# The last residual join of a two-layer decoder: three of eight block pairs move from VectorE to GpSimd

## The diff under test

GpSimd, after the loop over the layers, does pairs 3 and 4 of the first half and pair 4 of the second. VectorE keeps two pairs of the first half and three of the second; it joins one pair of the first half, then does the gate products of the last two blocks, and joins its second pair between them. The sync engine's stores go out in a new order.

```diff
@@ sync engine
-            for h in range(2):
-                for j in range(KT // 2):
-                    sy.wait_ge(xn_ready.sem, xn_ready.at(DEPTH - 1, (6 + h) * KT + 2 * j + 2))
+            n = xn_ready.at(DEPTH - 1, 6 * KT)
+            for h, j, ready, count in ((0, 0, xn_ready, n + 2), (0, 1, xn_ready, n + 4), (0, 2, xp_ready, 1),
+                                       (0, 3, xp_ready, 2), (1, 0, xn_ready, n + 6), (1, 1, xn_ready, n + 8),
+                                       (1, 3, xp_ready, 3), (1, 2, xn_ready, n + 10)):
+                    sy.wait_ge(ready.sem, count)
                     sy.dma_start(O["x"][:, 2 * j:2 * j + 2, h], x[:, 2 * j:2 * j + 2, h]).then_inc(x_stored.sem, 16)
@@ vector engine
                 def last_join(h, js):
 
+                    own, n = (2, 3)[h], 6 * KT + 4 * h
...
                         if j == 0:
                             scaled(0)
-                        if j < KT // 2 - 1:
+                        if j < own - 1:
                             scaled(j + 1)
-                        ve.wait_ge(yn_ready.sem, yn_ready.at(L, (6 + h) * KT + 2 * j + 2))
+                        ve.wait_ge(yn_ready.sem, yn_ready.at(L, n + 2 * j + 2))
...
-                    last_join(0, range(2))
+                    last_join(0, [0])
                     half_gated(KT - 2, 1)
                     half_gate(KT - 1, 1)
-                    last_join(0, [2])
+                    last_join(0, [1])
                     half_gated(KT - 1, 1)
                     add_square(L, 3, KT - 2, 1)
-                    last_join(0, [3])
-                    last_join(1, range(KT // 2))
+                    last_join(1, range(3))
@@ gpsimd, after the layers
+            L = DEPTH - 1
+            for n, (h, j) in enumerate(((0, 2), (0, 3), (1, 3))):
+                pair = lambda v: v[:, 2 * j:2 * j + 2, h]
+                po.wait_ge(r1_ready.sem, r1_ready.at(L, 6 + h + 1))
+                po.wait_ge(yg_ready.sem, ple_count(2 * j + 1, h))
+                po.tensor_tensor(pair(y_z), pair(y_z), r1[:, h:h + 1].to_broadcast([P, 2, HALF]), ALU.mult) \
+                  .then_inc(yp_ready.sem, 1)
+                po.wait_ge(yp_ready.sem, n + 1)
+                po.tensor_tensor(pair(x), pair(x), pair(y_z), ALU.add).then_inc(xp_ready.sem, 1)
```

More of the change, by code:

```diff
@@ L357, in build @@
         yn_ready = signal("normed_y_ready", 8 * KT)
+        yp_ready = signal("normed_y_ready_pool", 3)
         xn_ready = signal("x_ready", 8 * KT)
+        xp_ready = signal("x_ready_pool", 3)
         sx_ready = signal("x_square_ready", 8 * KT)
```

## What the kernel has to compute

```python
gate = jax.nn.sigmoid(_rms(x, w['g_ple_pre']) @ w['w_ple_gate'])
x = x + _rms(gate * (pe.astype(x.dtype) @ w['w_ple_proj']), w['g_ple_post'])
```

## The kernel as it stood

| what | value |
|---|---|
| median of 3 runs | 2401.77 us |
| the profiled execution's own time | 2397.87 us |
| its span in the trace | 2396.1 us |
| PE (TensorE matmul) busy | 2335.8 us, 97% |
| DVE (VectorE) busy | 1166.1 us, 49% |
| ACT (ScalarE) busy | 842.1 us, 35% |
| POOL (GpSimd) busy | 55.1 us, 2% |
| store of one pair, issue to landing | 272.0 KB, 2.2 us |

### Its profile

The page is one execution under the profiler, slowest core; times in us unless marked ns, Lnnn a source line. Parts: engine busy times, 40 slices in busy tenths (PEclk is TensorE's granted clock), DMA queues, the critical chain, the costliest instruction groups (busy, mean ns, idle before and its releaser), DMA issues. The chain is left out here.

```text
span 2396.1 us, 43002 instructions
## 1 busy us (share of the span) xinstructions
PE 2335.8 (97%) x18858; PEld 2248.1 (94%) x18858; DVE 1166.1 (49%) x1903; ACT 842.1 (35%) x1365; POOL 55.1 (2%) x78
## 2 busy tenths in 40 slices
PE   8999999999999999999999999999999999999997
PEld 8999999998679999999999999999886799999997
DVE  5333434776557333334763333356756563333346
ACT  5222223442445222323552222244425442222245
POOL 0000000021000000000000000000300000000000
PEclk9999999999999999999999999999999999999999
DMA  4222233221752222332222222323218322223321
GB/s 168 88 88 88 93 98 90 89 73 58 290 182 87 88 88 88 97 97 89 86 80 88 88 88 89 97 81 98 86 43 347 135 84 86 87 86 106 95 82 64
DMA packets 77801, 247.54 MB, mean 103 GB/s; under 512 B 14424, under 2 KB 21856, under 8 KB 77664
## 3 DMA queue, kind: packets, MB, share of 16 engines
q1 hardware_dynamic: 76304, 244.39, 31.7%
q10 hardware_dynamic: 1360, 1.20, 0.1%
HBM read 238.68 MB, written 6.88 MB: 102 GB/s over the span
## 5 line engine op out<-in xcount | busy, mean ns | idle before, releaser
L1194 ACT CAST wh<-raw 128x1024 fp32r<-128x1024 f32 (+2 forms) x362 | 372.1, 1029 | 1025.2 <-PE psum L572 928.7
L572 PE MATMUL psum<-xh,wh 128*128 128x272 f32 x3440 | 722.1, 291 | 4.8 <-DVE wl L1653 1.5
L572 PE MATMUL psum<-xh,wl 128*128 128x272 f32 x3440 | 713.8, 289 | 0.0
L572 PE MATMUL psum<-xl,wh 128*128 128x272 f32 x3440 | 711.6, 288 | 0.0
L1653 DVE TENSOR_TENSOR wl<-raw,wh 128x1024 fp32r<-128x1024 f32 (+2 forms) x362 | 434.8, 1202 | 281.0 <-ACT wh L1194 280.2
L572 PEld LDWEIGHTS psum<-xh,wh 128*128 128x128 f32 x3440 | 543.4, 189 | 10.4 <-issue 5.7
L572 PEld LDWEIGHTS psum<-xl,wh 128*128 128x128 f32 x3440 | 542.8, 189 | 0.0
L572 PEld LDWEIGHTS psum<-xh,wl 128*128 128x128 f32 x3440 | 539.2, 190 | 0.0
L572 PE MATMUL psum<-hh,wl 128*128 128x272 f32 x1232 | 255.0, 288 | 0.0
L572 PE MATMUL psum<-hh,wh 128*128 128x272 f32 x1232 | 254.7, 288 | 0.0
L572 PE MATMUL psum<-hl,wh 128*128 128x272 f32 x1232 | 254.0, 288 | 0.0
(11 more groups left out here) (303 smaller groups left out, 2194.1 us busy)
## 6 DMA issues: line engine op xcount, KB each, us to landing
raw<-in_weights SPq DMA_DIRECT2D x338, 512.0 KB, 3.5
kv<-in_kc SPq DMA_DIRECT2D x32, 672.0 KB, 8.9
kv<-in_vc SPq DMA_DIRECT2D x32, 672.0 KB, 6.5
raw<-in_weights SPq DMA_DIRECT2D x16, 320.0 KB, 4.8
raw<-in_weights SPq DMA_DIRECT2D x8, 384.0 KB, 6.0
x<-in_x SPq DMA_DIRECT2D x4, 544.0 KB, 7.3
out_x<-x SPq DMA_DIRECT2D x8, 272.0 KB, 2.2
out_v<-z SPq DMA_DIRECT2D x2, 816.0 KB, 4.1
```

The costliest lines, as they stand in the source:

```text
L572: ins = pe.matmul(T(t)[:, h, :], w, r[:, h, :], start=first and n == 0, stop=last and n == 2)
L1194: act.copy(wh[:, G % RING, 0:n], raw_of(G)[:, 0:n]).then_inc(hi.sem, 1)
```

## Timing with the edit

Run time stayed within half a per cent, up by 0.17%.

The changed kernel took 2405.33 us, the median of 19 runs (2399.34 to 2408.04); the kernel before, run beside it, 2400.97 us, the median of 19 (2397.24 to 2403.62). The ratio is 1.0017, 95% interval 1.0011 to 1.0023: slower by 4 us, where 2.4 us faster was forecast.

The account below looks back on a forecast made before the run. Only the last 17 us could change, a chain from the last gate product through VectorE's second-half join to a store. Gains of 1.3 + 1.3 less 0.2 us give 2.4 us: 2399.4 us predicted, between 2397.2 and 2402.0.

Parts of the forecast that it names:

- GpSimd's operations were costed as if VectorE went on at its own pace: Last 17 us: GpSimd's third pair ends near 2389.8, ahead of VectorE at about 2390.8, so GpSimd adds no time.
- The join of the second half: VectorE's work after the second half's r1: six operations instead of eight, 1.3 us gained, ending at about 2390.8.
- The order of VectorE's work: Ahead of the last gate product: one scale and one add leave its way, so the second half's join starts 1.3 us earlier.
- GpSimd's own time: GpSimd's tensor-tensor over 544 elements: 1.35 us on 128 partitions, an estimate taken from 4 partitions.
- The strongest way to a slower end: GpSimd's six operations at 3 us and more while VectorE reads the same memory: end near 2398, time about 2407 us.
- The stores: After the last add: 2.75 us of store before and after; four stores within 2 us may queue, costing some 0.2 us.

## Afterwards

### Why the forecast was wrong

The main cause: VectorE's operations with both inputs in SBUF (the on-chip memory that holds the activations) and GpSimd's tensor-tensor operations did not run at the same time. One waited until the other's whole instruction was done: an add of VectorE's that takes 0.72 us took 1.85 us beside GpSimd, and each of five such waits lengthened the path to the end by 1.15 us. With the six GpSimd operations cut to one element each, and all else of the change in place, the kernel took 2398.26 us (0.9992 of before); with six operations that read and whose results nobody uses added to the kernel before, 2406.19 us (1.0026); with six that only write (memsets), 2399.07 us (0.9998).

**GpSimd's operations were costed as if VectorE went on at its own pace.** That step failed. The forecast compared GpSimd's finish with VectorE's and found it early enough; it never added GpSimd's time to VectorE's. In the changed kernel VectorE was held six times, once by each GpSimd operation: three times ahead of the last gate product (VectorE's scaling of it out of PSUM), once behind it, and twice in the second half. From r1, the reciprocal root, of the first half to the start of the last gate product was forecast as about 2.3 us. It was 2.36 us with GpSimd's operations shrunk to one element, and 2.36 us with the new order alone and no GpSimd work, and 5.80 in the changed kernel: 3.44 us more, 1.15 us a turn. The join of the second half was forecast at 6 operations of 0.64 us, about 3.98 us with the hand-over, and took 6.30: 2.32 us more, 1.16 us a turn. That is 5.8 us against a forecast gain of 2.4. The sixth hold, 0.78 us in an add, was all but hidden: the path went by ScalarE's table load there, and the hold cost 0.15 us, since the sums of the squares began later.

The Trainium skill, SBUF — State Buffer, Who interferes with whom, says that a VectorE instruction with two SBUF inputs contends with a GpSimd instruction that reads SBUF and not with one that only writes. The same page of the Trainium skill, under SBUF: two separate sides, says that whichever of the two starts first gets the pair of memory ports that they share for the whole instruction, and that the other fully blocks. The traces agree: an add of 0.72 us took 1.85 us beside GpSimd's tensor-tensor, VectorE's rows of 544 elements end 0.58 us after GpSimd's, and memsets on GpSimd left VectorE's 721 ns as they were. In the changed kernel a gate product with one input in PSUM took its 0.43 us in the middle of a GpSimd add, one row of this kind.

**The order of VectorE's work was judged rightly.** Moving the last gate products ahead was forecast to gain 1.3 us. With that part alone the gate product started 2.36 us after r1 instead of 3.63, and the kernel took 2398.23 us, 0.9988 (0.9979 to 0.9998). Inside the whole change this gain shows only as a smaller loss, and only in the traces: GpSimd's pairs without the new order took 22.66 us from r1 to the end, against 21.37. In time they took 2406.18 us, 1.0031 (1.0018 to 1.0043), which isn't clear of the whole change.

**GpSimd's own time was right.** The estimate of 1.35 us for 544 elements on 128 partitions, taken from 4 partitions, met 1.33 us for the one operation that had its turn at once.

**The strongest way to a slower end named the right place and the wrong mechanism.** It had GpSimd's operations at 3 us and more while VectorE reads the same memory, with the end of the kernel waiting for GpSimd, and so a time of about 2407 us. GpSimd was done in time (its last add ended at 2396.89, VectorE's at 2400.01), in rows of at most 1.95 us; it was VectorE that waited. That 2407 lies near the measured 2405.33 is luck. It is luck, too, that the ratio of 1.0017 lies within 0.2% of before, the outcome that was given a chance of 0.93: a small gain was meant, and a small loss came.

**The stores were costed too low.** 0.2 us was forecast for the queueing of four stores that fall close together. The tail from the last add to the end grew from 2.75 to 3.59 us, by 0.84. It is 3.56 to 3.59 us in all three kernels with the new order of stores, the one with the shrunken GpSimd operations included, and 2.74 to 2.76 us in the kernels with the old one: GpSimd's pair, ready early, waits in the queue behind a later one of VectorE's, and three stores run back to back at the end. That this position in the queue is the cause is read from the DMA view; no run moved that store alone.

**The clock was not in the sum.** In the profiled execution the stretch from the last square to the second half's r1, with TensorE's sums over the partitions in it, took 0.89 us longer: 0.74 us since the granted clock had fallen to 0.50 (1.2 GHz) while TensorE waited 6.3 us for its inputs, and the 0.15 us of the late start. How much of the 0.74 belongs to the change stays open, for the clock had also fallen to 0.50 after a wait of 2.7 us, in the kernel with the new order alone, and was still at 1.00 (2.4 GHz) when the sums began after a wait of 4.0 us, in the kernel before.

In sum: 5.76 us of waiting turns, 0.15 of the late start, 0.74 of clock and 0.64 of stores (0.84 less the 0.2 that was foreseen) are 7.29 us, which is, but for rounding, the way from the forecast's -2.4 to the +4.93 us of the two traces. The timed runs show a smaller loss, 4.4 us between the medians.

### What to carry to other kernels

Before work is moved from VectorE to an idle GpSimd, look at where the inputs lie. Here VectorE's operations had both in SBUF and GpSimd's read SBUF, and their times added up: an operation that takes VectorE 0.64 us took GpSimd 1.33 us and held VectorE for 1.15 us, so that handing it over made the stretch longer, however idle GpSimd had been. GpSimd's memsets, which only write, ran side by side with VectorE (six of them, 0.9998 of before), and so did, in one row, a VectorE operation with one input from PSUM. And the first remedy to try for a late operation on the critical path is its place in its own engine's order: that alone gained 2.3 us between the medians (0.5 to 5.0 by the interval), where the whole change was to bring 2.4.

### What the runs showed that was not expected

- The turns alternated even where VectorE had its next operation ready: GpSimd's waiting one went first each time, so the slow neighbour cost a wait at every operation (two scales in 3.66 us instead of 1.36), not one wait in all.
- A wait of this kind showed neither as idle time nor with a releaser. It lay inside the row: the same add is 0.72 us or 1.85 us long. A group whose mean grows while its shape stays (the scales: 720 ns before, 1292 ns with six spare GpSimd operations that read) is the sign.
- A GpSimd operation of one element took between 0.19 and 0.78 us in the kernel with the shrunken operations, the longest where VectorE's scale had begun at the same time.
